# Attention: each step computes the next group's scores ahead of turning an earlier group's weights

**Profile.** How to read it: one execution, slowest core, us unless ns; L and a number is a source line. 1 busy time by engine, 2 the same in 40 slices (tenths; PEclk the granted TensorE clock), 3 DMA queues, 4 the chain that set the end, 5 groups by cost and what they waited for, 6 DMA issues and landing times.

```text
span 1348.9 us, 20046 instructions
## 1 busy us (share of the span) xinstructions
PE 1278.0 (95%) x7289; PEld 993.5 (74%) x7290; DVE 745.0 (55%) x1032; ACT 557.8 (41%) x791; POOL 275.9 (20%) x431
## 2 busy tenths in 40 slices
PE   4899999899999989999999979999999999999984
PEld 2666678898888856666688768888888888888851
DVE  5734232324422066667678874558897242458648
ACT  0432022333213155566534353447775332457522
POOL 0123320001200056666422120000000000000053
PEclk9999999899999999999999999999999999999997
DMA  9953320102031162121433469669999251649774
GB/s 332 336 187 124 129 71 1 63 1 79 0 102 36 48 199 64 33 63 33 159 117 125 168 232 367 233 247 357 398 399 384 83 212 62 249 165 396 287 249 163
DMA packets 138920, 234.55 MB, mean 174 GB/s; under 512 B 57472, under 2 KB 59080, under 8 KB 138856
## 3 DMA queue, kind: packets, MB, share of 16 engines
q1 hardware_dynamic: 128584, 196.42, 40.9%
q0 software_dynamic: 6496, 23.60, 5.1%
q10 hardware_dynamic: 3776, 13.67, 2.5%
HBM read 197.98 MB, written 35.68 MB: 173 GB/s over the span
## 4 chain that ended last, share of the span: by engine, by line
PE 66%; DVE 6%; POOL 4%; issue 3%; DMA 2%; ACT 1%; DVEq 0%; SPq 0%; POOLq 0%; ACTq 0%
PE psum L876 60%; POOL arena L2252 3%; PE psum L1110 2%; PE psum L1319 2%; DMA raw_even<-in_w_e_down 1%; PE psum L1325 1%; DVE arena L2191 1%; DVE arena L2190 1%; DVE arena L2183 1%; DVE arena L2182 1%; PE psum L990 0%; DMA arena<-expert_rows,smalls 0%; DMA h_rows<-arena 0%; DVE low_even L2132 0%; PE psum L1213 0%
## 5 line engine op out<-in xcount | busy, mean ns | idle before, releaser
L876 PE MATMUL psum<-arena 128*64 128x128 f32 (+10 forms) x1540 | 170.9, 360 | 24.9 <-DMA arena<-in_w_ada_mix 16.1
L876 PE MATMUL psum<-win_high,x_high 128*128 128x512 f32 x416 | 166.3, 400 | 1.8 <-DVE win_low L1849 1.8
L876 PE MATMUL psum<-high,h_high 128*128 128x512 f32 x416 | 162.5, 391 | 4.2 <-DVE h_low L2137 4.2
L876 PE MATMUL psum<-high,h_low 128*128 128x512 f32 x416 | 162.6, 391 | 0.0
L876 PE MATMUL psum<-win_low,x_high 128*128 128x512 f32 (+1 forms) x416 | 161.6, 391 | 0.0
L876 PEld LDWEIGHTS psum<-arena 128*64 128x64 f32 (+4 forms) x1540 | 86.2, 140 | 101.7 <-issue 70.6
L876 PE MATMUL psum<-win_high,x_low 128*128 128x512 f32 x384 | 149.8, 390 | 0.0
L2132 DVE TENSOR_TENSOR low_odd<-raw_odd,high 128x2048 fp32r<-128x2048 f32 x48 | 107.9, 2287 | 37.4 <-ACT high L1625 37.2
L2132 DVE TENSOR_TENSOR low_even<-raw_even,high 128x2048 fp32r<-128x2048 f32 x48 | 107.9, 2287 | 37.0 <-ACT high L1625 36.7
L1959 DVE TENSOR_TENSOR_SCAN arena<-arena,psum 128x512 f32<-128x512 f32 (+3 forms) x112 | 108.4, 1004 | 18.7 <-ACT arena L1569 18.6
L876 PEld LDWEIGHTS psum<-win_high,x_high 128*128 128x128 f32 x416 | 78.1, 188 | 33.3 <-issue 10.7
(11 more groups left out here) (287 smaller groups left out, 2282.1 us busy)
## 6 DMA issues: line engine op xcount, KB each, us to landing
raw_even<-in_w_e_gate SPq DMA_DIRECT2D x8, 2048.0 KB, 11.0
raw_even<-in_w_e_up SPq DMA_DIRECT2D x8, 2048.0 KB, 17.0
raw_even<-in_w_e_down SPq DMA_DIRECT2D x8, 2048.0 KB, 15.8
raw_odd<-in_w_e_gate SPq DMA_DIRECT2D x8, 2048.0 KB, 10.5
raw_odd<-in_w_e_up SPq DMA_DIRECT2D x8, 2048.0 KB, 16.9
raw_odd<-in_w_e_down SPq DMA_DIRECT2D x8, 2048.0 KB, 16.1
win<-in_w_in SPq DMA_DIRECT2D x7, 2048.0 KB, 8.0
expert_rows<-arena ACTq DMA_DIRECT2D x26, 512.0 KB, 6.2
```

What stands on the lines that cost most here:

```text
L876: pe_last[0] = nc.tensor.matmul(*x, **y)
```

**Old kernel.**

| | before |
|---|---|
| median of 3 executions | 1352.38 us (1347.73 to 1352.79) |
| the profiled execution | 1350.93 us, span 1348.9 us |
| TensorE matmul busy, share of the span | 1278.0 us, 95% |
| VectorE, ScalarE, GpSimd busy | 745.0, 557.8, 275.9 us |

**Computes.**

```python
def stick_breaking(q, k, v, q_offset):
    # A[t,s] = sigmoid(z_ts) * prod_{s<j<t} (1 - sigmoid(z_tj)), z = q.k / sqrt(d)
    def one_block(args):
        qi, i = args
        z = jnp.einsum('bhqd,bhkd->bhqk', qi, k) * (d ** -0.5)
        mask = (kpos[None, :] < tpos[:, None])[None, None]
        log_beta = jax.nn.log_sigmoid(z)
        log_one_minus = jnp.where(mask, jax.nn.log_sigmoid(-z), 0.0)
        later = lax.cumsum(log_one_minus, axis=3, reverse=True) - log_one_minus
        weights = jnp.where(mask, jnp.exp(log_beta + later), 0.0)
        return jnp.einsum('bhqk,bhkd->bhqd', weights, v)
```

**Modification.** In each step the scores of group s+1 are issued ahead of the turning of group s-2's weights instead of behind it; the values still come last. No instruction is added or taken away, and buffers and waits are the same.

```diff
             pe.wait_ge(s_rtc, TILES)
             qk(0)
             for s in range(NG + 3):
+                if s + 1 < NG:
+                    qk(s + 1)
                 if 2 <= s < NG + 2:
                     weights_turn(s - 2)
-                if s + 1 < NG:
-                    qk(s + 1)
                 if s >= 3:
                     values(s - 3)
```

**Estimate beforehand.** The prediction took TensorE to bound nearly all of the attention. With full steps unchanged and a quarter of its 11.3 us wait for GpSimd won, 1352.4 - 2.8 = 1349.6 us, between 1342 and 1356 us.

**Outcome.** About level: a run takes 0.24% more time than it did.

| | before | after |
|---|---|---|
| median of 20 executions each | 1350.53 us | 1354.20 us |
| ratio, with its 95% interval | 1 | 1.0024 [1.0013, 1.0034] |
| span of the profiled execution | 1348.9 us | 1353.8 us |

The change makes the kernel slower by 0.24%, some 3.2 us (3.7 us by the medians). The loss lies in the attention: from the first load of the scores (476.24 us before, 475.98 after) to the first matmul of the output projection (662.53 and 665.58) it takes 186.29 us before and 189.60 after, 3.31 us more. A middle pair of heads, measured on the chain of waits between the same instruction of two pairs, takes 45.43 us before and 46.73 after.

What follows compares the result with a forecast made beforehand.

Steps and rivals of the forecast that it cites:

- TensorE bounds nearly all of the attention: Attention: TensorE's matmuls are busy 178.24 of 185 us, VectorE 125.76, GpSimd 122.99; a new order can directly win 6.8 us idle.
- The wait behind the scores moves from the values to the turns and a full step costs the same: Full attention step: the 0.76 us wait while scores stream falls on the turns instead of the values; still 2.89 us.
- What the change can remove is TensorE's wait for GpSimd, 8.7 + 2.6 = 11.3 us, and a quarter of it, 2.8 us, is won: Ahead of the turns: scores of 1.06 us fill TensorE's waits for GpSimd, 11.3 us in all; some 2.8 us won.
- The prediction's own doubt: Where TensorE waits ahead of the turns, scan then differences are often the limit, so TensorE would wait elsewhere; no separate size.
- no work is added or removed: Full attention step: work unchanged, 2.89 us from scores 1.06, values 0.81 and turns 1.02.
- The strongest way to slower is a later copy and thus a later sigmoid: Turning behind scores delays copy and sigmoid by up to 1.06 us; 0.1 us in 68 steps is 6.8 us, 1359 us.

**Why the prediction was wrong.**

The forecast was a gain of 2.8 us, from 1352.4 to 1349.6 us; the kernel went from 1350.53 to 1354.20 us, a loss of 0.24%. The time lies inside the forecast range of 1342 to 1356 us and within the 0.5% that was held most likely, but only because the range was wide enough for a change of either sign: the direction and the mechanism were wrong.

The main cause of the loss: turned weights, turned cached keys and head sums share two PSUM banks, and in the new order only the values stand between the turning of a group's weights and the cached keys or head sums that use those banks next in the same step. In 13 of the 16 steps with cached keys the group turned there fills both banks; ScalarE needs 0.81 to 1.02 us to copy it out, and in 12 of them TensorE now waits for that copy. Its matmuls stood idle 5.9 us ahead of the cached keys' turns, where before they never waited, and 1.1 us more at other turns behind the same copy.

Three versions of the kernel show it. With cached keys and head sums moved to steps where one bank stays free, the changed order took 0.9999 [0.999, 1.0008] of the time before; the same move in the old order cost 0.28%. In that changed order all weights are still turned directly behind scores, so it is not this that costs. With the cached keys put directly behind the turned weights in the old order, the matmuls waited 14.8 us for the copy and the kernel lost 1.0%. The Trainium skill, "Perfetto Trace Analysis", section "Matmuls", says that independent matmul groups should rotate through different PSUM banks so that the eviction of one overlaps the next one's matmuls. The trace agrees: in the changed order the matmuls of the cached keys' turns waited 5.9 us on the shared banks, and not at all once the keys had a bank of their own (in a version that was 1.5% slower for another reason, told in the last section).

Point by point:

- "TensorE bounds nearly all of the attention": held only in part. Its matmuls are busy 178.24 of 185 us, but the chain of waits of the kernel before runs mostly over GpSimd's differences from 479 to 532 us, and again for 12.6 us at the start of the third and of the fourth pair of heads (565.25 to 577.85 us in the third). There TensorE and GpSimd are both close to the limit, so little is won when TensorE waits less.
- "The wait behind the scores moves from the values to the turns and a full step costs the same": held. A full step with four tiles of values takes 3.11 us in both orders, with 0.76 us of streaming ahead of the values before and ahead of the turns after.
- "What the change can remove is TensorE's wait for GpSimd, 8.7 + 2.6 = 11.3 us, and a quarter of it, 2.8 us, is won": the term was mis-sized. The 8.7 us are waits of weight loads and the 2.6 us waits of matmuls, and all four waits of matmuls are also among those of the loads, as here:

```profile
577.82 0.85 PEld L1110 LDWEIGHTS psum<-smalls,arena 128*128 128x128 f32 x8 [0.68 <-POOL arena L2252]
577.85 1.06 PE L1110 MATMUL psum<-smalls,arena 128*128 128x128 f32 x8 [0.62 <-POOL arena L2252]
```

Of the 21 waits of the loads, 14 are the 0.17 us that a junction costs anyway. The 11.3 us are also more than the 6.8 us in which TensorE's matmuls were idle in the whole stage. And the scores did not fill the wait: in the version that is free of most bank waits, the changed order with the moved steps, the matmuls still waited 2.4 us for GpSimd. The prediction's own doubt, that the chain of scan and differences is often itself the limit, was right and weighed too lightly. The changed order as it stands shows only 0.9 us of this wait, but there TensorE is also held up by the banks on its way to these turns, and no run tells the two apart.

- The step that failed is "no work is added or removed" taken as the whole account of the step. It was summed over scores, values and turns. The cached keys that ride behind the values in 16 steps were not in the sum, nor what the scores did for them: they were the cover for ScalarE's copy. The term that was put at nothing measured 5.9 us of idle matmuls. Before the change the weight loads of these turns stood idle for only 2.4 us, and a line that hardly waits was not looked at.
- "The strongest way to slower is a later copy and thus a later sigmoid": not what made the loss. VectorE did wait longer for the sigmoid (33.3 us instead of 18.8), but the version that removes the loss keeps 30.3 us of that wait.

What stays open: 0.3 of the 1.30 us that a middle pair loses are not traced to a wait. The loss of the whole stage, 3.31 us, also holds a difference of TensorE's mean granted clock in its first 25 us, 0.93 of full speed before and 1.00 after; what that is worth was not measured. And the changed order with the moved steps needs 45.85 us for a middle pair against 45.43 before: the waits of its matmuls there, 1.2 us instead of 0.8, account for that, 0.8 us for GpSimd and 0.4 us for ScalarE's copy. No run took these away.

**What to carry to other kernels.**

When instructions of an in-order engine are reordered, list for each shared buffer (here two PSUM banks) who uses it next and what lies between: work between two users is the cover for the copy, and it is used up without showing as a wait. Look also at the work that rides along in only some steps; a group with little idle time before the change may owe that to the neighbour that is being moved.

A wait's label moves with the order as well, so compare a step's length, or the waits of the matmuls, rather than the label's total. Don't add the waits of weight loads to those of matmuls: they can be the same wait, and what a new order can win is at most the idle time of the engine itself.

**What the runs showed of the hardware that was not expected.**

To give the cached keys a bank of their own, the scans' masks were moved from PSUM to SBUF. With the changed order a scan of 128x512 then rose from 1232 to 1550 ns and GpSimd's subtraction of the same size from 1037 to 1315 ns, and the kernel took 1.5% longer than before. Of these two, only the scan had an operand moved; the subtraction is slower only beside a scan. In that version the 14 of the 64 subtractions of this size that overlap no scan take 1037 ns on average, the 20 that run wholly beside scans 1525 ns; with the masks in PSUM the overlap makes no difference (1037 and 1038 ns). The Trainium skill, "SBUF — State Buffer", section "Who interferes with whom", states that a VectorE instruction with two SBUF inputs contends with a GpSimd instruction that reads SBUF. The trace agrees, with the numbers above.
